# Feed-forward: when the first down step's results are taken, and where the inverse root stands among the input roundings

### What is the reference?

```
def rmsnorm(x, g):
    xf = x.astype(jnp.float32)
    y = xf * lax.rsqrt(jnp.mean(xf * xf, axis=-1, keepdims=True) + EPS) * g.astype(jnp.float32)
    return y.astype(x.dtype)

def swiglu(h, w_gate, w_up, w_down):
    return (jax.nn.silu(h @ w_gate) * (h @ w_up)) @ w_down
...
    x = x + 0.5 * rmsnorm(swiglu(rmsnorm(x, ng[0]), p['w_ffn_gate'][i, 0],
                                 p['w_ffn_up'][i, 0], p['w_ffn_down'][i, 0]), ng[1])
```

### Which lines change?

In VectorE's program the low part of the first quarter (four tiles of `y`, first token half) is cut in two. Two tiles go first; then all four results of the first down step are taken, then the other two tiles and the other three quarters follow. Before, the whole first quarter went first, and the second quarter stood between the two tiles of results. In ScalarE's program the first quarter is rounded before the third difference, not behind it, and `pre_root` of the first token half stands behind all eight roundings of the second half, not behind four. The counts that the semaphores wait for follow.

```diff
         H_HI = [0, None, 23, 46, 69, 85]
-        H_LO = [0, None, 20, 40, 60, 76]
+        H_LO = [0, None, 21, 42, 63, 79]
...
             def low_difference(r, n):
-                pool.wait_ge(h_hi, H_HI[r] + 16 + n + 1)
+                pool.wait_ge(h_hi, H_HI[r] + 16 + n + 1 + (n == 2))
...
-                pe.wait_ge(h_lo, H_LO[r] + 20)
+                pe.wait_ge(h_lo, H_LO[r] + 21)
...
+                high_quarter(0)
                 high_difference(2)
-                high_quarter(0)
...
                 for k in range(4):
                     high(r, 1, k)
                 square_input(r, 1, 0)
-                pre_root(r, 0)
                 for k in range(4, 8):
                     high(r, 1, k)
+                pre_root(r, 0)
                 square_input(r, 1, 1)
...
-                def low_quarter(n):
-                    ks, hf = ((slice(0, HK4), 0), (slice(0, HK4), 1), (slice(HK4, KT), 1), (slice(HK4, KT), 0))[n]
+                def low_quarter(n, ks=None):
+                    part, hf = ((slice(0, HK4), 0), (slice(0, HK4), 1), (slice(HK4, KT), 1), (slice(HK4, KT), 0))[n]
+                    ks = ks or part
                     src = tf[:, 1] if n == 1 else y[:, ks, cols(hf)]
-                    dve.wait_ge(h_hi, H_HI[r] + 19 + n + 1)
+                    dve.wait_ge(h_hi, H_HI[r] + 19 + n + (n > 0))
...
-                low_quarter(0)
+                low_quarter(0, slice(0, 2))
                 dve.wait_ge(h_lo, H_LO[r] + 17)
-                for hf in range(2):
-                    evict(steps[4], 0, hf)
-                low_quarter(1)
-                for hf in range(2):
-                    evict(steps[4], 1, hf)
-                low_quarter(2)
-                low_quarter(3)
-                dve.wait_ge(h_lo, H_LO[r] + 20)
+                for m in range(2):
+                    for hf in range(2):
+                        evict(steps[4], m, hf)
+                low_quarter(0, slice(2, HK4))
+                for n in range(1, 4):
+                    low_quarter(n)
+                dve.wait_ge(h_lo, H_LO[r] + 21)
```

### What does the profiler show before the change?

One profiled execution on the slowest core, in us unless ns is written; L12 is line 12 of the kernel. 1 busy time (PEld: TensorE's weight loads), 2 busy tenths in 40 slices (PEclk: granted clock), 3 DMA queues, 4 the chain that ended last, 5 costly groups with the idle time before them and its releaser, 6 DMA issues. The chain is left out here.

```text
span 2381.8 us, 45306 instructions
## 1 busy us (share of the span) xinstructions
PE 2259.5 (95%) x17755; PEld 2175.2 (91%) x17755; DVE 1599.2 (67%) x3011; ACT 1066.7 (45%) x2180; POOL 1094.0 (46%) x841
## 2 busy tenths in 40 slices
PE   7999999799999999999998799999998988999998
PEld 6999999599999999999997798888887888999998
DVE  5785585978585787855855665857665347776585
ACT  4453344444353454434446546364552325444353
POOL 2665653056665636656542013041224533665562
PEclk9999999799999999999998899999999998999999
DMA  4233323013324222333223243525445341332322
GB/s 127 80 94 103 107 80 113 22 54 97 117 89 124 89 80 81 94 103 107 73 72 92 74 130 108 141 72 142 133 130 169 114 156 45 98 103 87 96 85 78
DMA packets 298701, 235.61 MB, mean 99 GB/s; under 512 B 45531, under 2 KB 288884, under 8 KB 298203
## 3 DMA queue, kind: packets, MB, share of 16 engines
q1 hardware_dynamic: 298491, 232.72, 32.4%
HBM read 207.22 MB, written 27.93 MB: 99 GB/s over the span
## 5 line engine op out<-in xcount | busy, mean ns | idle before, releaser
L895 POOL TENSOR_TENSOR w_l<-raw,w_h 128x512 fp32r<-128x512 f32 (+1 forms) x424 | 529.0, 1268 | 310.2 <-ACT w_h L1629 310.0
L895 POOL TENSOR_TENSOR w_l<-wsum,w_h 128x512 fp32r<-128x512 f32 x216 | 332.7, 1548 | 365.9 <-ACT w_h L1629 365.9
L1150 PE MATMUL acc<-hid,w_h 128*128 128x272 f32 x2432 | 463.0, 289 | 12.1 <-DVE y L2237 12.1
L1629 ACT ACTIVATE w_h<-raw 128x512 fp32r<-128x512 f32 (+1 forms) x576 | 323.0, 585 | 171.4 <-PE acc L1150 112.7
L1150 PEld LDWEIGHTS acc<-hid,w_h 128*128 128x128 f32 x2432 | 384.6, 189 | 13.8 <-issue 13.7
L1150 PE MATMUL acc<-hid,w_l 128*128 128x272 f32 x1216 | 350.6, 288 | 0.0
L2239 DVE TENSOR_TENSOR y<-acc,y 128x272 f32<-128x272 f32 x192 | 84.8, 441 | 253.6 <-PE acc L1150 230.9
L1629 ACT ACTIVATE w_h<-wsum 128x512 fp32r<-128x512 f32 x216 | 134.9, 624 | 260.1 <-DVE wsum L2174 244.2
L1150 PEld LDWEIGHTS acc<-hid,w_l 128*128 128x128 f32 x1216 | 230.0, 189 | 0.0
L1340 PE MATMUL acc<-hhi,dhi 128*128 128x272 f32 (+1 forms) x1040 | 197.9, 312 | 19.1 <-POOL hlo L1026 4.3
L2158 DVE TENSOR_TENSOR w_l<-raw,w_h 128x512 fp32r<-128x512 f32 x152 | 173.8, 1152 | 34.8 <-ACT w_h L1629 32.9
(11 more groups left out here) (343 smaller groups left out, 5949.3 us busy)
## 6 DMA issues: line engine op xcount, KB each, us to landing
raw<-in_w_ffn_gate_dram SPq DMA_DIRECT2D x44, 1024.0 KB, 5.3
raw<-in_w_ffn_up_dram SPq DMA_DIRECT2D x44, 1024.0 KB, 5.4
raw<-in_w_ffn_down_dram SPq DMA_DIRECT2D x48, 768.0 KB, 4.2
wraw<-in_dn_w_in_dram SPq DMA_DIRECT2D x48, 512.0 KB, 4.8
raw<-in_w_ffn_down_dram SPq DMA_DIRECT2D x16, 512.0 KB, 3.3
room<-in_state_delta_dram SPq DMA_DIRECT2D x16, 512.0 KB, 5.1
out_delta_sample_dram<-room SPq DMA_DIRECT2D x16, 512.0 KB, 4.8
wraw<-in_dn_w_out_dram SPq DMA_DIRECT2D x16, 512.0 KB, 4.3
```

Of the source, the lines that this page charges most:

```text
L895: pool.tensor_tensor(w_l[o % RING][:, 0:n, :], source(step, i), w_h[o % RING][:, 0:n, :].bitcast(F), ALU.subtract)\
L1150: last = pe.matmul(acc[m][:, hf, 0:HT], w[o % RING][:, k % HK4, :], hid[:, k, z, cols(hf)], start=(k == 0 and j == 0), stop=(k == step.til ...
L1629: act.activation(w_h[o % RING][:, 0:n, :], source(step, i), ACT.Copy).then_inc(op_hi, 1)
```

### What were the times without the change?

| what | value |
|---|---|
| time, median of three runs (lowest to highest) | 2379.91 us (2377.67 to 2380.16) |
| the profiled execution: its time, its span | 2383.87 us, 2381.8 us |
| busy share of the span: TensorE (PE), VectorE (DVE), ScalarE (ACT), GpSimd (POOL) | 95%, 67%, 45%, 46% |
| mean granted TensorE clock | 0.978 of full speed |
| TensorE idle in down steps, waiting for VectorE's line 2237 (`evict` of chunk 0) | 12.1 us, 7 times |
| TensorE idle in `first_gate`, waiting for ScalarE's line 1607 (`high`) | 13.0 us, 12 times |

### What happened to the run time?

The kernel now needs 0.52% more time.

The kernel with the change took 2394.11 us (median of 4 runs, 2392.07 to 2396.43), the kernel before 2380.03 us beside it. The ratio is 1.0052, 95% interval 1.0039 to 1.0066: slower by 0.5%, some 12 us by the ratio and 14 us by the two medians, where 12.5 us of gain were forecast. The profiled execution took 2392.07 us, its span is 2390.0 us, 8.2 us above that of before; it was the quickest of the four runs.

The account below looks back on a forecast made before the run. TensorE was taken to bound the kernel, so only its halts count. 2379.9 - 9.5 (first gates) - 3 (down steps) = 2367.4 us, range 2361 to 2374.

Parts of the forecast that it names:

- 3 us of gain: Second down steps of the four feed-forwards: shortened halt, mostly moved to the third step; net 0 to 1.5 us each, say 3.
- The first gate: First gate product, second token half: halt goes, saving about 2.1 us each; with low clock 8 to 11 us, say 9.5.
- 0.125 us for a matmul: First gate product: pace of an undisturbed group, eight in 1.16 us, so the eight matmuls need 1.0 us.
- What the gate's gain meets next: After the first gate: less gain if GpSimd's low weight parts for the next step, about 1.65 us earlier, become the limit.
- Half a quarter instead of a whole one: Before the second down step: half a first quarter shortens the 2.71 us halt to about 0.5 us.
- VectorE's "work is unchanged": Down steps: VectorE works without a gap from 85.72 to 95.36, its work unchanged, starting about 0.8 us earlier.
- most of the halt would move to the third step: Second down step would end near 92.9, its first result be taken only near 95, moving most of the halt.
- The clock: Down steps: granted clock of 0.52 behind the halt hides under VectorE's work today; moved, it may cost 1.2 us.
- The way to a slower kernel: Moved halts grow 2 us each, low clock open, low weight parts swallow first gain: about 2386 us; chance slower 0.03.

### Why was the prediction wrong?

**The main cause.** The kernel became 0.5% slower because of the change to the down steps. VectorE's low parts of the input stood ahead of the taking of the second down step's results before as well, but with copies of results between them and the first quarter whole in front. Now half of that quarter lies behind the taking of the first step's results, the pieces follow each other, and GpSimd holds them up for longer: VectorE needs 11.86 us, where it needed 9.64, from its first low part to the second step's first result. TensorE, released only 0.56 us earlier into the second step (8.32 us after the start of the first, before 8.88), halts 2.53 us before the third, and the low clock behind such a halt may fall where nothing hides it. With the down steps' change alone the kernel took 2391.17 us, ratio 1.0039 (1.0025 to 1.0054); with it, but two of the low parts behind those results, 2377.82 us, ratio 0.9988 (0.9979 to 0.9997), and no halt before the third step. For the moved root alone no difference was measured: 1.0007 (0.9997 to 1.0016).

Of the 26.7 us between forecast and measurement the two parts of the change have about as much each: at the root 9.5 us of gain were forecast and none was measured, at the down steps 3 us of gain were forecast and some 10 us of loss measured.

**The first gate: right, with some luck.** 8 to 11 us were forecast from taking the inverse root off the path of four roundings. TensorE's time from the second half of the gate to the first up step fell from 38.98 to 28.27 us over the four feed-forwards, 10.7 us. Some 3 us of it are the low clock, which the forecast left open in number: it fell into two of the four gates in the trace of before, and into none in another trace whose gate was the same (35.88 us). (The 0.125 us for a matmul in the forecast is the pace from start to start; 1.16 us over eight would be 0.145.)

**What the gate's gain meets next: missed.** The forecast looked one step on only for the low weight parts that TensorE reads, and counted them as a limit on a start. Their cost was another: GpSimd, fed sooner, began them while VectorE normalised the input, and the eight normalising operations took 5.78 instead of 3.72 us. TensorE waited 2.0 to 2.3 us in the first up step for gate results taken behind them, and that step took 59.81 instead of 49.07 us over four feed-forwards: all of the 10.7 us. The halts are 8.3 us of it; in the last feed-forward the step took 16.03 us against 14.54 to 14.70 in the others, the granted clock behind its halt being 0.62 and then 0.53 in two windows of 2 us. When GpSimd's two operations were made to start some 2 us later, with VectorE's order untouched, normalising took 3.71 us and the kernel with the moved root 2376.74 us, ratio 0.9979 (0.9969 to 0.9989). So the forecast gain was there, and was spent; even then only some 5 us of it came through.

**Half a quarter instead of a whole one: mis-sized.** The first halt was to shrink from 2.71 to about 0.5 us, by half of a 2.74 us operation and a start 0.8 us earlier. The half took 3.05 us. It began at 83.90, 0.09 us behind a GpSimd operation that ended at 86.37 (83.81 and 2.56), and ended 0.58 us behind that one. With GpSimd's operation moved away it took 0.72 us (the kernel then took 2394.23 us, for the pieces behind it met GpSimd instead, and the halt before the third step was 4.88 us). More than half of the 2.74 us before was waiting too: the whole quarter ended 1.15 us behind GpSimd's operation, and four tiles took 1.28 us where GpSimd was done. Halving the work halved only that part, and the earlier start only lengthened the wait, since GpSimd's operation began no earlier, counted from the start of the first down step. The halt became 2.17 us.

**That VectorE's "work is unchanged": the step that failed.** It is unchanged, in elements; in time it went from 9.64 to 11.86 us, from the first low part to the second step's first result. An estimate of the work alone, from the durations without hold-up (0.72 us for two tiles, 1.28 for four, some 1.5 for four copies), is 6.6 us before and 6.8 after, so the waiting for GpSimd grew from some 3 to some 5 us. Before, the copies of results from the accumulators stood between the low parts. Such copies are not held up: each takes 0.42 to 0.44 us in either kernel, and four took 1.48 us beside GpSimd's operations, since they overlap. Now the low parts follow each other, and of the five pieces three took 2.38 us or more, where the last, with GpSimd done, took 1.28 us. The forecast did say that most of the halt would move to the third step. It priced that from a VectorE program 0.8 us earlier, where at the second step's first result it was one 1.4 us later, counted from the start of the first down step: from the second down step's start to the third's TensorE took 8.74 to 8.80 us in each feed-forward, before 6.87 to 7.95 us.

**The clock: the direction was right, the size too low.** The forecast gave 1.2 us for a halt whose low clock lay open. In the trace after, the granted clock fell to 0.50 behind the halt before the third step in two of the four feed-forwards, and that step then took 7.60 us instead of 6.05: 1.55 us each. In the other two it had fallen behind the earlier halt and was hidden. That the low clock of before was hidden was not quite so: where it fell, the second step took 7.37 and 7.95 us, where it did not, 6.87.

The way to a slower kernel that the forecast named, at 2386 us, was of the right kind: the gate's gain swallowed, the moved halts grown, their clock open. Its terms, 2 us and 1.2 us in each of four feed-forwards on top of 2379.9 us, come to 2392.7 us and not to 2386, if the gain is swallowed whole; 2394.11 us were measured. It was given 3 chances in 100; GpSimd's operations were counted for when they start and not for what runs beside them.

The Trainium skill, page "SBUF — State Buffer", section "Who interferes with whom", says that a VectorE instruction with two inputs in SBUF contends with a GpSimd instruction that reads SBUF, that the ports they share are an exclusive lock, and that the order of issue decides which of the two blocks; a VectorE instruction with at most one SBUF input, outside the modes with two ports, does not contend. This case agrees: 3.05 us begun behind GpSimd's and 0.72 us without it for an operation with two SBUF inputs, while the copies from the accumulators kept their 0.42 to 0.44 us each.

### What carries over to other kernels?

When a path is shortened, look at what the freed engines start sooner and what runs beside them: here a gain of 10.7 us at one gate was lost whole in the next step, by two GpSimd operations that now met VectorE's. The duration of a VectorE operation in a profile may be mostly waiting for GpSimd; before counting on half the work taking half the time, compare where it ends with where GpSimd's operation ends. A halt taken from before one step and given to a VectorE queue of the same length comes back before the next step, so the queue has to go behind the results that TensorE needs, not just be cut in pieces.

### What did the runs show of the hardware?

VectorE and GpSimd hold each other up operation by operation, not by sharing a rate: two tiles of 272 columns took 0.72 us alone and 3.05 us when begun 0.09 us behind a 2.56 us GpSimd operation, and they ended 0.58 us behind its end; four tiles, in the kernel before, ended 1.15 us behind it. Beside low parts GpSimd is slower as well: in the first feed-forward the four low weight parts of the third and fourth down step took 9.20 us beside the order of before and 7.06 us beside that of after, 2.1 us less, nearly what VectorE lost (2.2 us).

A halt of TensorE of 2 to 3 us was followed by a granted clock of 0.50 in some places and not in others. Of the two halts in the down steps of the kernel after, one had it in each feed-forward, and which one it was moved the time of the third step by 1.55 us. In the kernel before, the 2.7 us halt there had it in two feed-forwards of four.
